# Down projection of a decoder block: the order of its seven block products, and who owns which accumulator

## What was changed

The fourth and the fifth product change places, so that the products read x, y, x, y, x, y, x. The product that is now fourth gets banks of its own (`D_BANK`); its activations are the sum that is added into `a12` in place, and that sum is made in the third product, behind the sum of the product that is now fifth. `c12` is made in two joins: from the new banks, and, behind the fifth product, from the accumulating banks by tile, ahead of the sixth product's first groups. ScalarE loads the square-root table in the second product.

```diff
-A_BANK, B_BANK, C_BANK = 0, 2, 4
-DOWN_CHAIN = ((A_BANK, True), (B_BANK, True), (C_BANK, True), (A_BANK, False), (C_BANK, False), (A_BANK, False),
+A_BANK, B_BANK, C_BANK, D_BANK = 0, 2, 4, 6
+DOWN_CHAIN = ((A_BANK, True), (B_BANK, True), (C_BANK, True), (D_BANK, True), (A_BANK, False), (A_BANK, False),
               (A_BANK, False))
-DOWN_SOURCE = (("x", "in", 1), ("y", "in", 1), ("x", "added", 1), ("x", "added", 2), ("y", "in", 2), ("y", "added", 1),
+DOWN_SOURCE = (("x", "in", 1), ("y", "in", 1), ("x", "added", 1), ("y", "in", 2), ("x", "added", 2), ("y", "added", 1),
                ("x", "added", 3))
+DOWN_SUMS_BEFORE = {2: 2, 3: 6, 5: 8}
...
             for g in range(DG):
-                add_down("x", 1, 0, 3, g)
+                add_down("y", 0, 1, 3, g)
             for g in range(DG):
-                add_down("y", 0, 1, 4, g)
+                add_down("x", 1, 0, 4, g)
...
-                if 2 <= n <= 5:
-                    act_e.wait_ge(down_sum, 2 * (n - 1))
+                if n in DOWN_SUMS_BEFORE:
+                    act_e.wait_ge(down_sum, DOWN_SUMS_BEFORE[n])
...
-            keep_at = {DG + 4: (0, c11), 3 * DG + 4: (2, c22), 4 * DG + 4: (3, c12)}
+            keep_at = {DG + 4: (0, c11), 3 * DG + 4: (2, c22)}
             for s in range(2, 4 * DG):
+                if s == DG + 1:
+                    nc.scalar.preload_act_table(ACT.Sqrt)
                 down_hi(s)
...
+            def down_sums(m, part):
...
+                if m == 0:
+                    dve.wait_ge(act_done, FT)
                 else:
+                    dve.wait_ge(down_sum, 2 * m)
+                if m in (1, 3):
+
+                    dve.wait_ge(da_lo_done, 2 * (m + 2))
+                dst, in0, in1, op = ((down_s, a21, a22, ALU.subtract), (down_s, down_s, a11, ALU.subtract),
+                                     (a12, down_s, a12, ALU.add), (down_s, a11, a21, ALU.subtract))[m]
+                nc.vector.tensor_tensor(dst[:, k, :], in0[:, k, :], in1[:, k, :], op).then_inc(down_sum, 1)
...
+            def join_c12():
+
+                dve.wait_ge(dw_used, DG * 4)
+                dve.wait_ge(kept, 2)
+                for t in range(2):
+                    last = nc.vector.tensor_tensor(c12[:, t, :], bank[:, D_BANK + t, :], c22[:, t, :], ALU.add)
+                last.then_inc(joined, 1)
+
+            def join_u2():
+
+                dve.wait_ge(joined, 2)
+                for t in range(2):
+                    if t == 0:
+                        dve.wait_ge(u2_done, 1)
+                    else:
+                        dve.wait_ge(dw_used, DG * 5)
+                    nc.vector.tensor_tensor(c12[:, t, :], c12[:, t, :], bank[:, A_BANK + t, :], ALU.subtract
+                                            ).then_inc(joined, 1)
...
                 down_lo(s)
-                if g in (1, 2) and 2 <= n + 1 <= 5:
-                    down_sums(n + 1, g - 1)
+                if g in (1, 2) and n in (1, 2, 4):
+                    down_sums({1: 0, 2: 1, 4: 3}[n], g - 1)
+                if g in (2, 3) and n == 2:
+                    down_sums(2, g - 2)
                 if g in (4, 5) and s < 6 * DG:
                     down_form_lo(n + 1, g - 4)
                 if g == 4:
                     if n == 2:
                         join(1, c11, True, ALU.add, 1)
-                    if n == 5:
-                        join(4, c12, True, ALU.subtract, 3)
+                    if n == 4:
+                        join_c12()
+                if s == 5 * DG + 1:
+                    join_u2()
...
+            pe.wait_ge(da_lo_done, 2 * 5)
+            pe.wait_ge(kept, 1)
+            groups_in_turn(4, range(DG - 2))
+            groups_by_tile(4, tail, None, u2_done)
+            pe.wait_ge(da_lo_done, 2 * 6)
+            groups_by_tile(5, first, 3, None)
+            groups_in_turn(5, middle)
+            groups_by_tile(5, tail, None, u3_done)
```

More of the change, by code:

```diff
@@ L378, in hybrid_block @@
         joined = sem("joined")
+        u2_done = sem("u2_done")
         u3_done = sem("u3_done")
@@ L424, in down_form @@
             if n == 1:
+                return act[:, DK:FT, first]
+            if n == 3:
                 return act[:, DK:FT, first]
@@ L995, in _ @@
                     keep(*keep_at[s])
-            act_e.wait_ge(joined, 2)
+            act_e.wait_ge(joined, 4)
             for t in range(2):
@@ L1001, in _ @@
             for t in range(2):
-                act_e.wait_ge(joined, 3 + t)
+                act_e.wait_ge(joined, 5 + t)
                 first_half(4 + t, 2 + t, 1, c22[:, t, :])
@@ L1375, in down_form_lo @@
                                         ALU.subtract).then_inc(da_lo_done, 1)
-            def down_sums(n, part):
+            def down_sums(m, part):
                 k = DOWN_PARTS[part]
@@ L1382, in down_sums @@
                 a21, a22 = act[:, 0:DK, HALF:SEQ], act[:, DK:FT, HALF:SEQ]
-                if n >= 3:
-                    dve.wait_ge(down_sum, 2 * (n - 2))
-                    dve.wait_ge(da_lo_done, 2 * n)
-                else:
[L1387 to L1390, removed]
+                if m == 0:
+                    dve.wait_ge(act_done, FT)
+                else:
+                    dve.wait_ge(down_sum, 2 * m)
[4 more added lines that the diff above has]
+                nc.vector.tensor_tensor(dst[:, k, :], in0[:, k, :], in1[:, k, :], op).then_inc(down_sum, 1)
             def join(n, dst, from_bank_first, op, kept_no):
@@ L1833, in _, with groups_in_turn, groups_by_tile @@
             pe.wait_ge(post, 5 * LAST_Q)
-            for n in range(DOWN_PRODUCTS - 1):
+            def groups_in_turn(n, groups):
+                for g in groups:
+                    pe.wait_ge(dw_lo_done, DG * n + g + 1)
+                    down_group(n, g, range(2)).then_inc(dw_used, 1)
+            def groups_by_tile(n, groups, before, after):
+                for t in range(2):
+                    if before is not None:
+                        pe.wait_ge(joined, before + t)
+                    for g in groups:
+                        if t == 0:
+                            pe.wait_ge(dw_lo_done, DG * n + g + 1)
+                        mm = down_group(n, g, (t,))
+                        if t == 1:
+                            mm.then_inc(dw_used, 1)
+                    if t == 0 and after is not None:
+                        mm.then_inc(after, 1)
+            first, middle, tail = range(TAIL_GROUP), range(TAIL_GROUP, DG - 2), range(DG - 2, DG)
+            for n in range(4):
                 pe.wait_ge(da_lo_done, 2 * (n + 1))
@@ L1838, in _ @@
                     pe.wait_ge(post, 5 * SP_PAIRS)
[L1839 to L1850, removed]
+                groups_in_turn(n, range(DG))
+            pe.wait_ge(da_lo_done, 2 * 5)
[6 more added lines that the diff above has]
+            groups_by_tile(5, tail, None, u3_done)
             pe.wait_ge(da_lo_done, 2 * DOWN_PRODUCTS)
@@ L1854, in _ @@
             for t in range(2):
-                pe.wait_ge(joined, 3 + t)
+                pe.wait_ge(joined, 5 + t)
                 for g in range(TAIL_GROUP):
```

## What the kernel has to compute

```
x  = x + rms_norm(mixed, g_post_mix)
h2 = rms_norm(x, g_pre_ffn)
ff = (silu(h2 @ w_gate) * (h2 @ w_up)) @ w_down     # 512x2816 @ 2816x1024
return x + rms_norm(ff, g_post_ffn)
```

## Baseline

| | |
|---|---|
| time, median of three | 586.13 us |
| the profiled execution: its time, its span | 585.19 us, 583.5 us |
| TensorE busy in the span | 573.6 us (98%) |
| VectorE, ScalarE busy | 459.5 us (79%), 314.6 us (54%) |
| TensorE busy from 503 to 518 us, and from 518 to 533 us | 15.00 and 15.00 us |
| VectorE busy in the same two stretches | 12.56 and 12.57 us |
| first and last start of a down-stage matmul | 473.1 us, 577.65 us |

### Profiler output for the unedited kernel

The page is one execution under the profiler, slowest core; times in us unless marked ns, Lnnn a source line. Parts: engine busy times, 40 slices in busy tenths (PEclk is TensorE's granted clock), DMA queues, the critical chain, the costliest instruction groups (busy, mean ns, idle before and its releaser), DMA issues.

```text
span 583.5 us, 9854 instructions
## 1 busy us (share of the span) xinstructions
PE 573.6 (98%) x3517; PEld 511.9 (88%) x3517; DVE 459.5 (79%) x740; ACT 314.6 (54%) x520; POOL 127.5 (22%) x136
## 2 busy tenths in 40 slices
PE   7999999999999999999999999999999999999996
PEld 5878888888888878899999999999999998888884
DVE  4768888888768864779888887978798678888787
ACT  7636666566544544547353544445363465547752
POOL 1111011132200010063423223242423004344100
PEclk9999999999999999999999999999999999999999
DMA  7643433334123470302232313232231449999833
GB/s 296 179 151 111 120 94 108 125 92 127 55 74 120 137 285 36 109 37 72 77 141 77 140 72 144 72 110 106 102 113 72 144 151 286 261 215 205 163 144 144
DMA packets 27322, 76.82 MB, mean 132 GB/s; under 512 B 3194, under 2 KB 3194, under 8 KB 27292
## 3 DMA queue, kind: packets, MB, share of 16 engines
q1 hardware_dynamic: 18204, 54.83, 26.8%
q0 software_dynamic: 9088, 21.61, 16.9%
HBM read 69.06 MB, written 4.22 MB: 126 GB/s over the span
## 4 chain that ended last, share of the span: by engine, by line
PE 96%; DMA 1%; DVE 1%; ACT 1%; issue 0%; SPq 0%; DVEq 0%; ACTq 0%
PE bank L1765 12%; PE bank L1764 12%; PE bank L1763 12%; PE bank L1511 11%; PE bank L1513 11%; PE bank L1512 11%; PE bank L1817 6%; PE bank L1821 6%; PE bank L1819 6%; PE bank L1645 3%; PE bank L1633 2%; PE bank L1557 2%; PE bank L1623 1%; PE bank L1621 1%; DMA x_sb<-in_x 1%; PE bank L1604 1%
## 5 line engine op out<-in xcount | busy, mean ns | idle before, releaser
L1765 PE MATMUL bank<-tok_hi,form_lo 128*128 128x256 f32 x320 | 90.6, 283 | 0.0
L1764 PE MATMUL bank<-tok_lo,form_hi 128*128 128x256 f32 x320 | 90.6, 283 | 0.0
L1763 PE MATMUL bank<-tok_hi,form_hi 128*128 128x256 f32 x320 | 90.6, 283 | 0.0
L1511 PE MATMUL bank<-hn_hi,w_hi 128*128 128x512 f32 (+2 forms) x200 | 78.8, 394 | 0.1
L1513 PE MATMUL bank<-hn_hi,w_lo 128*128 128x512 f32 (+2 forms) x200 | 77.0, 385 | 0.0
L1512 PE MATMUL bank<-hn_lo,w_hi 128*128 128x512 f32 (+2 forms) x200 | 76.8, 384 | 0.0
L1765 PE MATMUL bank<-hn_hi,form_lo 128*128 128x256 f32 x240 | 67.9, 283 | 0.0
L1764 PE MATMUL bank<-hn_lo,form_hi 128*128 128x256 f32 x240 | 67.9, 283 | 0.0
L1763 PE MATMUL bank<-hn_hi,form_hi 128*128 128x256 f32 x240 | 67.9, 283 | 0.0
L1763 PEld LDWEIGHTS bank<-tok_hi,form_hi 128*128 128x128 f32 x320 | 61.4, 192 | 0.0
L1764 PEld LDWEIGHTS bank<-tok_lo,form_hi 128*128 128x128 f32 x320 | 61.4, 192 | 0.0
(11 more groups left out here) (199 smaller groups left out, 1394.2 us busy)
## 6 DMA issues: line engine op xcount, KB each, us to landing
raw<-in_w_in_units SPq DMA_DIRECT2D x24, 512.0 KB, 3.4
raw<-in_w_gate_units SPq DMA_DIRECT2D x22, 512.0 KB, 3.3
raw<-in_w_up_units SPq DMA_DIRECT2D x22, 512.0 KB, 4.2
down_x<-in_w_down POOLq DMA_DIRECT2D x15, 512.0 KB, 11.6
down_y<-in_w_down SPq DMA_DIRECT2D x10, 512.0 KB, 11.6
raw<-in_w_out SPq DMA_DIRECT2D x8, 512.0 KB, 3.3
q_lh<-q_hl POOLq DMA_DIRECT2D x12, 256.0 KB, 2.8
down_x<-in_w_down SPq DMA_DIRECT2D x5, 512.0 KB, 4.3
```

Source lines behind the costliest of these rows:

```text
L1511: nc.tensor.matmul(out_ap, sh, mh, start=first, stop=False)
L1763: nc.tensor.matmul(out_ap, sh, mh, start=first and k == 0, stop=False, skip_group_check=True)
L1764: nc.tensor.matmul(out_ap, sh, ml, start=False, stop=False, skip_group_check=True)
L1765: mm = nc.tensor.matmul(out_ap, sl, mh, start=False, stop=k == HK - 1, skip_group_check=True)
```

## Measured

Run time went up by 0.72%.

The changed kernel takes 590.36 us as the median of six runs (589.88 to 590.74); the kernel before took 586.15 us beside it (585.61 to 586.56, six runs). The ratio is 1.0072, with a 95% interval of 1.0059 to 1.0085: slower, by 4.2 us.

A forecast was written before the change was run, and what follows sets the result against it. The prediction took TensorE to bound the down stage without slack; holes of 3.3 us ahead of the fourth product and 0.4 us ahead of the sixth add 3.7 us to 586.1 us, giving 589.8 us, range 588.4 to 591.4.

The forecast's parts named there:

- nothing was to be gained: Down stage: TensorE's 462 matmuls follow each other every 0.227 us, so a reordering can only keep this or open a hole.
- the moved table load: ScalarE's square-root table load, 1.28 us, stands beside TensorE's work and moves into an idle 1.67 us: worth nothing.
- The step from the second sum to the hole: Ahead of the fourth product: VectorE's added a12 sum delays its weight remainder 4.2 us, less 0.9 slack: 3.3 us hole.
- The second hole: Ahead of the sixth product, which waits for the c12 join behind two weight remainders: 0.1 to 0.9 us, say 0.4.
- The way to no loss: Relieved accumulating loads around 512 to 520 us let ScalarE and VectorE hide the second sum: 586.1 us; within 0.2%, chance 0.07.
- The sum, 3.7 us: Whole kernel: the end moves by 3.7 us, from holes of 3.3 and 0.4 us in TensorE, which has no slack.

The follow-up runs named there:

- the best kernel with the new order: Changed kernel with the third product's last weights ahead of the fourth's activation rounding in both lists, and the c12 join cut in two by tile: 586.25 us.
- the four kernels tried behind it: Changed kernel without a12 sum, 586.64 us; with weights first, 586.44; with weights first and c12 join cut in two, 586.25; kernel before plus a12 sum, 589.91.

## Review

### Why the prediction was right, and where its sum fell short

The main cause: the change makes VectorE add the a12 sum (1.76 and 1.48 us, with a weight remainder of 1.22 us in between) in the third product, ahead of ScalarE's rounding of the fourth product's activations. The weights that both engines have behind that rounding in their lists come 4.3 us late, and TensorE, which had no idle time in this stage before, waits 3.34 us for them; the fourth product starts 3.61 us late. Adding this sum alone to the kernel before cost 3.6 us (589.91 against 586.29 us, the stage longer by 3.79 us); leaving it out of the changed kernel gave all but 0.35 us back (586.64 us). It is the place and not the amount of work: with the sum kept and the weights put ahead of that rounding in both lists, the changed kernel took 586.44 us.

- That nothing was to be gained held. TensorE's starts filled the stage before without a hole (104.52 us for 462 matmuls), and the best kernel with the new order reached 586.25 us, not less.
- That the moved table load is worth nothing held. It took 1.28 us in both kernels; in its new place, between two weight roundings, ScalarE's idle time shrank from 1.67 to 0.36 us, and in the old one TensorE did not wait for ScalarE either.
- The step from the second sum to the hole: the forecast took the sum's delay, 4.2 us, less the 0.9 us for which the fourth product's first weight remainder had lain ready, and got 3.3 us of hole. The delay held (4.3 us measured). That the holes add up to 3.34 us is in part luck. The start of the fourth product, which the forecast worked out, came 3.61 us late, because only 0.70 us of the 0.9 could be used, mostly since TensorE starts the product some 0.15 us behind the remainder's end (522.68 and 522.83 us), which the forecast left out. Of the 3.61 us, 0.27 us are not holes but long intervals behind the first two of them. The place was off too. The forecast put all of it ahead of the fourth product; 2.20 us of it (1.59 and 0.61) already stand inside the third product, whose own fifth and sixth weight groups lie behind the same rounding. What was left ahead of the fourth product was 1.14 us. Each wait that TensorE has served, and each long interval behind it, shortens the next wait: the last remainder in the row set the total.
- The second hole, ahead of the sixth product, where the c12 join for tile 0 had come to stand behind two weight remainders, was forecast at 0.4 us and measured at 0.36. With tile 0 of the join moved ahead of the second of these remainders the hole was gone.
- The way to no loss, that the relief of the accumulating loads would let the two engines run ahead, did not come about. ScalarE no longer waits for a load between 512 and 521 us, where it waited 1.5 to 2.0 us each before, but both lists are run in order, and the rounding that waits for VectorE (6.36 us of idle time ahead of it) stands first.
- The sum, 3.7 us, was short of the measured 4.2 us in two places. The start of the fourth product was put 0.3 us too early (3.3 for 3.61 us). And there was no term for the intervals behind a hole, which are longer than the usual 0.227 us from start to start: behind the holes ahead of the fourth and of the sixth product they cost 0.23 us together. The late start of 3.61 us, these 0.23 us and the sixth product's hole of 0.36 us make the 4.20 us. The long intervals behind the first two holes add nothing, since the fourth product's start was set by its remainder.

### What to carry to other kernels

When work moves into another stage, follow it through every in-order list that waits for it: the price falls on whatever stands behind the waiting instruction, here weights of the same product that had nothing to do with the sum. VectorE was busy for 76 and 90% of the two stretches with the large holes, and it starved the engine that bounds them by the order of its work; before taking work away, put what is needed first ahead of the instruction that waits. Where the bounding engine already runs without a hole, easing loads or buffers that it never waited for has no gain to give.

### What the runs showed of the hardware

TensorE's granted clock stayed at 1.00 (the 2.4 GHz level) in the stretches with the holes of up to 1.6 us, and from the second interval behind a hole on the matmuls were back at 0.23 to 0.24 us from start to start; the holes cost their own length and the long intervals behind them, and nothing by the clock.

The long first interval goes with a late weight load. In the running stream the load of a matmul's weights starts 0.22 us ahead of it: before the change at 517.81 us for the matmul at 518.04. After the change, behind two of the holes, it starts with its matmul (516.73) or 0.03 us ahead of it (522.83):

```profile
516.73 0.19 PEld L1847 LDWEIGHTS bank<-dw_hi,da_hi 128*128 128x128 f32 x1 [1.85 <-DVE dw_lo L1373]
...
522.80 0.19 PEld L1847 LDWEIGHTS bank<-dw_hi,da_hi 128*128 128x128 f32 x1 [1.37 <-issue]
```

The next matmul starts at 517.07 and 523.13, in both cases 0.34 us behind the load. In the traces of the changed kernel and of the four kernels tried behind it this holds at each of the eleven matmuls whose load came late and whose interval was over 0.25 us, also at two where TensorE had not stopped and the load came 0.06 to 0.07 us ahead. So it is the lateness of the load that goes with the long interval, and not the stop. This is read from the traces; no run set out to test it.

The table load took 1.28 us, and cost ScalarE hardly more than that. In the kernel before, a row ends at 560.77 us, the load runs from 560.78 to 562.06, and the square root starts at 562.08:

```profile
560.58 0.19 ACT L970 ACTIVATION_READ_ACCUMULATOR ff_sq<-c 128x1 f32 x1
...
562.08 0.30 ACT L984 ACTIVATE std<-half_sum,half_eps 128x1 f32<-128x1 f32 x1
```

The Trainium skill's page "ScalarE: Activation LUTs", section "What ACT_TABLE_LOAD costs", gives about 1283 ns for the load, which agrees, and about 1380 ns more for a drain, which this trace does not show: from the end of the row ahead to the start of the row behind it is 1.31 us.
